# A two-layer diffusion trunk on one core: the order of the first norm and the first weight units is rearranged

## The chip, the cores and the metric

The kernel runs on one core of one Trainium2 chip. The metric is the device time of one execution, in microseconds; lower is better.

## The reference

The program computes a trunk of two layers over 256 latent tokens and 256 context tokens of width 1024. Each layer is a half-step SwiGLU block, a token mixer and a second half-step SwiGLU block. What the change touches is the head of the first block:

```python
def rmsnorm(x, w):
    y = xf * lax.rsqrt(jnp.mean(xf * xf, axis=-1, keepdims=True) + EPS)
    return y * w
def ffn_half(h, mod, k0, norm_w, wg, wu, wd):
    u = modulate(rmsnorm(h, norm_w), mod[:, k0], mod[:, k0 + 1])   # x * (1 + scale) + shift
    y = (silu(u @ wg) * (u @ wu)) @ wd
    return h + 0.5 * mod[:, k0 + 2] * y
mod = silu(c) @ ada_w + ada_b          # shift, scale and gate, for latent and for context
lbs = cumsum(softmax(lower_bounds)) - softmax(lower_bounds)[:, :1]
```

## The kernel before

**Layout.** Channels lie on the 128 partitions in 8 chunks; the 512 tokens (two streams of 256) are columns. Each fp32 product is three products of reduced-precision halves: high times high, high times low, low times high. ScalarE makes the high part of a weight unit (`w_hi`, L946), VectorE the low part (`w_lo`, L1313), and they do the same with the normed chunk u (`u_hi`, L1046; `u_lo`, L1402). A weight unit is 128 x 1024 (512 KB); four slots of `raw` hold units, and SP refills a slot when TensorE has signalled the unit as used (L327).

**What happens in the first 52 us.** Everything here is particular to norm 0 (n == 0).
- Transfers: SP issues c in columns, the residual `h` in four pieces (L314), then the 16 start pieces in four groups (`start_g`, L311) with three weight units between group 0 and group 1 (L317), then a fourth unit and c for later. ScalarE issues `cols` (biases, norm weights, lower bounds, L1254) and the identity (L1255), both on one semaphore.
- ScalarE then runs silu of c into `c_pad` (L1258), the exponent for the lower bounds (L1260) and the first square root of a small tile (`load_sqrt`, L994), each with a table load, and squares h chunk by chunk (L955, L960). VectorE computes `pick` and the lower bounds (L1805 to L1823) and adds the squares (L1378).
- TensorE runs warm-up matmuls (L430, 12 calls, a wait for silu of c, 22 calls; a float32 call shows as two records), then the column totals of the squares (L504, L512), half of start group 0 (L412, eight matmuls), the spread of 1/std over the partitions (L522), the other half, and the columns.
- A start group g multiplies silu of c with a part of ada_w that makes shift and scale of chunks 2g and 2g + 1. Its rows are copied out by ScalarE (`group_out`, L989), turned into columns by TensorE (`start_columns`, L424, eight matmuls) and taken over by VectorE (`start_out`, L1352 to L1354).
- Per chunk d: VectorE scales h (`scaled`, L1395), ScalarE adds the shift and rounds (L1046), VectorE makes u_lo (`low`, L1402).
- TensorE multiplies three weight units side by side (g = 0 to 2, `AHEAD`), chunk by chunk: `first_chunk` for chunk 0 (L534), `abreast` for chunks 1 to 4 (L576, L578, L582), then units one after the other for the rest (L595 to L599). The start groups and columns stand between these products in program order. Unit 3 follows (L392).
- Behind the last u_hi ScalarE loads the silu table, computes `silu_c` (L1053) and then makes unit 3's high part. GpSimd's first loads wait for the last u_hi (L349).

Each engine works its list in program order, so the order of the calls is written out by hand in `norm_total`, `first_chunk`, `abreast` (TensorE) and `norm` (ScalarE and VectorE).

## Time and profile before

| | us |
|---|---|
| median of 3 executions | 1959.3 |
| lowest, highest | 1957.01, 1963.1 |
| the profiled execution, its own time | 1957.31 |
| its span in the profile | 1955.6 |
| mean granted TensorE clock (share of full speed) | 0.997 |

| engine | busy us (share of the span) |
|---|---|
| TensorE, matmuls | 1925.6 (98%) |
| VectorE | 1252.6 (64%) |
| ScalarE | 790.3 (40%) |
| GpSimd | 73.7 (4%) |

Times in the profile are microseconds from the span's start. PE is TensorE (PEld its weight loads), DVE is VectorE, ACT ScalarE, POOL GpSimd, SP SyncE; a q behind a name marks the engine's sequencer issuing a transfer. L and a number is a line of the kernel. A row of the timeline gives start, length, engine, line, operation, what it writes and reads, a count, and in brackets the idle time of the engine before it with what ended it. Rows of one line that follow one another are merged. A matmul's end is modelled, and the next may start before it.

### The profile page before, as it was taken

The numbers are of one execution on the slowest core, as the hardware profiler recorded it, in microseconds if no ns is written. First come the engines' busy times: TensorE is split into PE (matmuls) and PEld (weight loads), VectorE is DVE, ScalarE is ACT, GpSimd is POOL, SyncE is SP. The second block draws the span as 40 slices with busy tenths as digits, with TensorE's granted clock in tenths as the row PEclk, the third lists the DMA queues.
The fourth block names the chain that finished last, engine by engine and source line by source line (L and its number), as shares of the span: only waits on it lengthen the run. The fifth ranks groups of instructions, "written<-read, shape, count | busy, mean of one in ns | idle before, by whom it ended". The sixth has DMA issues, their size and how long they took to land.

```text
span 1955.6 us, 28532 instructions
## 1 busy us (share of the span) xinstructions
PE 1925.6 (98%) x9851; PEld 1637.8 (84%) x9851; DVE 1252.6 (64%) x2029; ACT 790.3 (40%) x1091; POOL 73.7 (4%) x145
## 2 busy tenths in 40 slices
PE   8999999999999999999999999999999998999998
PEld 5888888888888888888888888888888898899997
DVE  5566575766666466657576675756757778576555
ACT  5322222455554323532322354222224676445444
POOL 0000000000000000000000000000100000000000
PEclk9999999999999999999999999999999999999999
DMA  7544544432223343355445434444543333555554
GB/s 286 181 162 160 157 166 161 160 109 96 66 75 114 96 140 108 118 156 187 140 163 174 156 98 157 166 158 139 203 139 124 108 98 108 169 170 184 188 189 150
DMA packets 78682, 287.42 MB, mean 147 GB/s; under 512 B 8904, under 2 KB 9168, under 8 KB 77968
## 3 DMA queue, kind: packets, MB, share of 16 engines
q1 hardware_dynamic: 58464, 212.37, 33.3%
q0 software_dynamic: 19568, 73.35, 11.3%
q8 instruction: 48, 0.79, 0.2%
q10 hardware_dynamic: 576, 0.70, 0.1%
q14 instruction: 26, 0.21, 0.0%
HBM read 285.34 MB, written 1.05 MB: 146 GB/s over the span
## 4 chain that ended last, share of the span: by engine, by line
PE 92%; DVE 3%; DMA 2%; ACT 2%; issue 1%; ACTq 0%; SPq 0%; DVEq 0%
PE bank L392 26%; PE bank L393 26%; PE bank L394 26%; DMA raw<-weights 2%; PE bank L707 2%; PE bank L624 1%; PE bank L625 1%; PE bank L622 1%; PE bank L757 1%; PE bank L763 1%; PE bank L758 1%; ACT w_hi L946 1%; PE bank L872 1%; DVE norm_t L1395 0%; PE bank L582 0%
## 5 line engine op out<-in xcount | busy, mean ns | idle before, releaser
L392 PE MATMUL bank<-u_hi,w_hi 128*128 128x512 f32 (+1 forms) x1824 | 664.4, 364 | 0.2 <-DVE w_lo L1313 0.2
L393 PE MATMUL bank<-u_lo,w_hi 128*128 128x512 f32 (+1 forms) x1824 | 655.3, 359 | 0.0
L394 PE MATMUL bank<-u_hi,w_lo 128*128 128x512 f32 (+1 forms) x1824 | 655.2, 359 | 0.0
L1313 DVE TENSOR_TENSOR w_lo<-raw,w_hi 128x1024 fp32r<-128x1024 f32 x382 | 466.3, 1222 | 249.3 <-ACT w_hi L946 220.3
L946 ACT ACTIVATE w_hi<-raw 128x1024 fp32r<-128x1024 f32 x382 | 402.5, 1055 | 429.5 <-DMA raw<-weights 428.5
L394 PEld LDWEIGHTS bank<-u_hi,w_lo 128*128 128x128 f32 x1824 | 344.8, 189 | 51.4
L392 PEld LDWEIGHTS bank<-u_hi,w_hi 128*128 128x128 f32 x1824 | 344.9, 189 | 51.0 <-issue 0.7
L393 PEld LDWEIGHTS bank<-u_lo,w_hi 128*128 128x128 f32 x1824 | 345.0, 189 | 50.5 <-issue 0.7
L1324 DVE SCALAR_TENSOR_TENSOR junk<-ada_raw,silu_c 128x1024 bf16<-128x1024 f32 x256 | 298.0, 1219 | 0.0
L392 PE MATMUL bank<-hid_hi,w_hi 128*128 128x512 f32 (+1 forms) x680 | 253.8, 373 | 0.0
L394 PE MATMUL bank<-hid_hi,w_lo 128*128 128x512 f32 (+1 forms) x680 | 252.7, 372 | 0.0
L393 PE MATMUL bank<-hid_lo,w_hi 128*128 128x512 f32 (+1 forms) x680 | 252.7, 372 | 0.0
L1070 ACT ACTIVATE silu_t<-bank 128x512 f32<-128x512 f32 (+1 forms) x88 | 47.9, 544 | 354.2 <-PE bank L394 353.1
L1513 DVE TENSOR_TENSOR hid_t<-silu_t,bank 128x512 f32<-128x512 f32 (+1 forms) x88 | 54.6, 621 | 203.4 <-ACT silu_t L1070 202.3
L392 PEld LDWEIGHTS bank<-hid_hi,w_hi 128*128 128x128 f32 x680 | 128.1, 188 | 22.6 <-issue 0.2
L393 PEld LDWEIGHTS bank<-hid_lo,w_hi 128*128 128x128 f32 x680 | 128.1, 188 | 22.2 <-issue 0.2
L394 PEld LDWEIGHTS bank<-hid_hi,w_lo 128*128 128x128 f32 x680 | 128.1, 188 | 22.2
L1485 DVE SCALAR_TENSOR_TENSOR h<-bank,gate_c,h 128x256 f32 (+1 forms) x160 | 70.2, 478 | 68.1 <-PE bank L394 66.9
L357 POOL DMA_DIRECT2D ada_raw<-adaw x126 | 66.5, 528 | 1190.2 <-DVE junk L1324 1190.2
L1517 DVE TENSOR_TENSOR hid_lo<-hid_t,hid_hi 128x512 f32 (+1 forms) x88 | 55.1, 626 | 78.1 <-ACT hid_hi L1072 78.1
L1615 DVE TENSOR_TENSOR S<-S,T 128x256 f32<-128x256 f32 (+1 forms) x192 | 78.5, 464 | 19.4 <-PE bank L698 11.6
L1072 ACT ACTIVATE hid_hi<-hid_t 128x512 f32 (+2 forms) x88 | 51.0, 579 | 71.5 <-DVE hid_t L1513 71.5
(218 smaller groups left out, 1642.1 us busy)
## 6 DMA issues: line engine op xcount, KB each, us to landing
raw<-weights SPq DMA_DIRECT2D x382, 512.0 KB, 3.5
ada_raw<-adaw POOLq DMA_DIRECT2D x128, 512.0 KB, 4.3
start_g<-weights SPq DMA_DIRECT2D x16, 512.0 KB, 15.4
box<-box POOLq DMA_DIRECT2D x4, 1024.0 KB, 7.7
h<-resid SPq DMA_DIRECT2D x4, 512.0 KB, 6.1
silu_c<-c SPq DMA_DIRECT2D x1, 1024.0 KB, 17.4
poolw<-poolw POOLq DMA_DIRECT2D x2, 256.0 KB, 9.8
gate_rows<-gate_dram POOLq DMA_DIRECT2D x1, 512.0 KB, 4.6
```

The lines of the kernel that those rows point to most:

```text
L357: pool.dma_start(ada_raw[:, j, :], adaw[bass.ds(i * 2 + j, 1)].rearrange("a p n -> (a p) n")).then_inc(s_aland[j], 16)
L392: pe.matmul(ps, w_hi[:, slot, k, :], hi(k), start=first, stop=False)
L393: pe.matmul(ps, w_hi[:, slot, k, :], lo(k), start=False, stop=False)
L394: mm = pe.matmul(ps, w_lo[:, slot, k, :], hi(k), start=False, stop=last)
L946: act.activation(view(w_hi, (j % RING) * UNIT, [1, UNIT]), raw[:, j % RING, :], ACT.Copy).then_inc(s_hi, 1)
L1072: act.activation(hid_hi[:, bass.ds(i * 2 + b, 1), 0:nt].rearrange("p a n -> p (a n)"), hid_t[:, b, 0:nt], ACT.Copy).then_inc(s_hid_hi, 1)
L1313: dve.tensor_tensor(view(w_lo, (j % RING) * UNIT, [1, UNIT]), raw[:, j % RING, :], view(w_hi, (j % RING) * UNIT, [1, UNIT]).bitcast(F32), ...
L1324: dve.scalar_tensor_tensor(out=junk[:, s, :], in0=ada_raw[:, j, :], scalar=1.0, in1=silu_c[:, s, :], op0=ALU.mult, op1=ALU.mult, accum_out ...
L1485: ins = dve.scalar_tensor_tensor(out=hd, in0=ps[:, span(s)], scalar=gate_c[:, s, bass.ds(d, 1)], in1=hd, op0=ALU.mult, op1=ALU.add)
L1513: dve.tensor_tensor(hid_t[:, b, 0:nt], silu_t[:, b, 0:nt], bank[2 * b + 1][:, 0:nt], ALU.mult).then_inc(s_up_free, 1)
L1517: dve.tensor_tensor(hid_lo[:, bass.ds(f, 1), 0:nt].rearrange("p a n -> p (a n)"), hid_t[:, b, 0:nt], hid_hi[:, bass.ds(f, 1), 0:nt].rearra ...
L1615: return dve.tensor_tensor(t, t, view(Th, d * ALL + (1 - side) * hb, *cut, [0, hb]), ALU.mult)
```

## The change

All of it lies in norm 0 and the chunks behind it.
- `h`: SP issues two pieces, ScalarE the other two behind `cols` and the identity.
- `cols` and the identity get a semaphore each; VectorE computes the lower bounds ahead of `pick`, and ScalarE's exponent waits for three steps of VectorE instead of four. TensorE waits for `pick` only before columns 0.
- Warm-up: 20 calls instead of 22 behind the wait; 4, 4, 3 and 5 further calls between the totals and the first products.
- Start group 1's first half moves from behind columns 0 to behind the first products; the halves of groups 2 and 3 and columns 2 and 3 move between the products of chunks 1 to 5.
- `first_chunks` takes in chunk 1 and starts with high parts; seven chunks instead of five go side by side.
- ScalarE copies group 0 out ahead of unit 0's high part, groups 1 to 3 at chunks 2, 4 and 6; VectorE makes the low parts of units 0 and 1 later.

The diff, without the two lines that name semaphores (indentation cut):

```diff
@@ -61,7 +61,8 @@
 START_PIECES = 4
 QUARTERS, QUARTER = 4, 32
 GROUP_BANK, COL_BANK = (0, 3, 6, 3), (2, 4, 4, 6)
-WARM_UP, WARM_MORE = 12, 22
+WARM_UP, WARM_MORE = 12, 20
+START_BUSY = (4, 4, 3, 5)
 KEEP_BUSY = (2, 3, 5)
 ROW_BANK = (6, 7, 3, 4)
 LAST_NORM = 3 * NLAYER - 1
@@ -310,7 +312,7 @@
             n = START_PIECES * g + k
             sp.dma_start(start_g[g][k][:], weights[n]).then_inc(s_start[n], 16)
 
-    for k in range(ND // 2):
+    for k in range(2):
         sp.dma_start(h[:, 2 * k:2 * k + 2, :], resid_in[:, 2 * k:2 * k + 2, :]).then_inc(s_hland[k], 16)
     group(0)
     for u in range(AHEAD):
@@ -418,6 +420,8 @@
     def start_columns(g):
 
         pe.wait_ge(s_rows, g + 1)
+        if g == 0:
+            pe.wait_ge(s_pick, 1)
         if g == 2:
             pe.wait_ge(s_colout, 4)
         for t in range(4):
@@ -513,6 +517,7 @@
                                ones[:, 0:1], start=False, stop=True, skip_group_check=True)
             mm.then_inc(s_ssq, 1)
         if n == 0:
+            warm(bank[1], START_BUSY[0])
             start_group(0, range(2))
 
         keep_busy(n, KEEP_BUSY[1])
@@ -522,39 +527,66 @@
             pe.matmul(bank[5 + 2 * s][:, 0:TOK], ones[:], view(diag, s * TOK, [1, TOK]), start=True, stop=True
                       ).then_inc(s_bc, 1)
         if n == 0:
+            warm(bank[1], START_BUSY[1])
             start_group(0, range(2, 4))
+            warm(bank[1], START_BUSY[2])
             start_columns(0)
-            start_group(1, range(2))
+            warm(bank[1], START_BUSY[3])
         keep_busy(n, KEEP_BUSY[2])
         residual_rows(n, 9, 16)
 
-    def first_chunk():
-
-        def product(g, w, u, cells, start=False):
-            return pe.matmul(bank[g][:, cells], w[:, g, 0, :], u[:, 0, cells], start=start, stop=False,
+    def first_chunks():
+
+        def product(g, k, w, u, cells, start=False):
+            return pe.matmul(bank[g][:, cells], w[:, g, k, :], u[:, k, cells], start=start, stop=False,
                              skip_group_check=True)
 
+        whole = slice(0, ALL)
         pe.wait_ge(s_colout, 2)
         for s in streams(ALL):
             pe.wait_ge(s_uhi if s else s_ufirst, 1)
             for g in range(AHEAD):
                 pe.wait_ge(s_hi, g + 1)
-                product(g, w_hi, u_hi, span(s), start=(s == 0))
+                product(g, 0, w_hi, u_hi, span(s), start=(s == 0))
         pe.wait_ge(s_ulo, 1)
         for g in range(AHEAD):
-            product(g, w_hi, u_lo, slice(0, ALL))
+            product(g, 0, w_hi, u_lo, whole)
+        start_group(1, range(2))
+        pe.wait_ge(s_lo, 1)
+        product(0, 0, w_lo, u_hi, whole)
+        pe.wait_ge(s_uhi, 2)
+        for g in range(AHEAD):
+            product(g, 1, w_hi, u_hi, whole)
         start_group(1, range(2, 4))
         for g in range(AHEAD):
             pe.wait_ge(s_lo, g + 1)
-            product(g, w_lo, u_hi, slice(0, ALL))
+            for k in range(int(g == 0), 2):
+                product(g, k, w_lo, u_hi, whole)
         start_columns(1)
+        pe.wait_ge(s_ulo, 2)
+        for g in range(AHEAD):
+            mm = product(g, 1, w_hi, u_lo, whole)
+        mm.then_inc(s_used, START)
+        start_group(2, range(2))
+
+    def start_between(k):
+
+        if k == 2:
+            start_group(2, range(2, 4))
+        if k == 3:
+            start_columns(2)
+        if k == 4:
+            start_group(3, range(2, 4))
+        if k == 5:
+            start_columns(3)
 
     def abreast(nt, unit, n_norm):
 
         at = u_count(n_norm)
         side_by_side = 5 if nt == ALL else 4
         if n_norm == 0:
-            first_chunk()
+            side_by_side = ND - 1
+            first_chunks()
         else:
             for g in range(AHEAD):
                 pe.wait_ge(s_lo, unit - START + g)
@@ -568,7 +600,7 @@
                               stop=False, skip_group_check=True)
                     pe.matmul(bank[g][:, span(s)], w_lo[:, g, 0, :], u_hi[:, 0, span(s)], start=False,
                               stop=False, skip_group_check=True)
-        for k in range(int(n_norm == 0), side_by_side):
+        for k in range(0 if n_norm else 2, side_by_side):
             pe.wait_ge(s_uhi, at + k + 1)
             for g in range(AHEAD):
                 if k == 0 and nt == ALL:
@@ -577,18 +609,14 @@
                           skip_group_check=True)
                 pe.matmul(bank[g][:, 0:nt], w_lo[:, g, k, :], u_hi[:, k, 0:nt], start=False, stop=False,
                           skip_group_check=True)
+            if n_norm == 0:
+                start_between(k)
             pe.wait_ge(s_ulo, at + k + 1)
             for g in range(AHEAD):
                 mm = pe.matmul(bank[g][:, 0:nt], w_hi[:, g, k, :], u_lo[:, k, 0:nt], start=False, stop=False,
                                skip_group_check=True)
-            if n_norm == 0 and k == 1:
-                mm.then_inc(s_used, START)
-                start_group(2, range(4))
-            if n_norm == 0 and k == 2:
-                start_columns(2)
-                start_group(3, range(4))
             if n_norm == 0 and k == 3:
-                start_columns(3)
+                start_group(3, range(2))
         for g in range(AHEAD):
             for k in range(side_by_side, ND):
                 pe.wait_ge(s_ulo, at + k + 1)
@@ -923,8 +951,7 @@
     warm(bank[7], WARM_UP)
     pe.wait_ge(s_silu_c, 1)
     warm(bank[7], WARM_MORE)
-    pe.wait_ge(s_load, 32)
-    pe.wait_ge(s_pick, 1)
+    pe.wait_ge(s_ident, 16)
     n_norm = 0
     for layer in range(NLAYER):
         ffn(layer, 0, n_norm)
@@ -1011,8 +1038,8 @@
             rows_out(0)
             rows_out(1)
         if n == 0:
+            group_out(0)
             split_next(START, None, 0)
-            group_out(0)
             split_next(START, None, 1)
         def high(s, d):
             act.wait_ge(s_nt, 2 * ND * n + 4 * s + d + 1)
@@ -1035,12 +1062,8 @@
                 split_next(mix_base(n // 3), None, AHEAD - 1)
             if n == 0 and d == 1:
                 split_next(START, None, 2)
-            if n == 0 and d == 2:
-                group_out(1)
-            if n == 0 and d == 3:
-                group_out(2)
-            if n == 0 and d == 5:
-                group_out(3)
+            if n == 0 and d in (2, 4, 6):
+                group_out(d // 2)
             for s in streams(nt):
                 act.wait_ge(s_nt, 2 * ND * n + 2 * d + (s + 1) * 2 * TOK // nt)
                 ins = act.activation(u_hi[:, d, span(s)], norm_t[:, d % 4, span(s)], ACT.Identity,
@@ -1252,11 +1275,13 @@
             square(n_norm + 1, d, res_count(layer, 0) + len(PARTS) * ND)
 
     act.dma_start(cols[:], cols_in).then_inc(s_load, 16)
-    act.dma_start(ident[:], ident_in).then_inc(s_load, 16)
+    act.dma_start(ident[:], ident_in).then_inc(s_ident, 16)
+    for k in range(2, ND // 2):
+        act.dma_start(h[:, 2 * k:2 * k + 2, :], resid_in[:, 2 * k:2 * k + 2, :]).then_inc(s_hland[k], 16)
     act.wait_ge(s_ccland, 16)
     act.wait_ge(s_pad, 1)
     act.activation(c_pad[:, :, 0:2], c_cols[:], ACT.Silu).then_inc(s_silu_c, 1)
-    act.wait_ge(s_chain, 2 + NLAYER)
+    act.wait_ge(s_chain, 1 + NLAYER)
     act.activation(lb_e[:, 1, :], lb_e[:, 0, :], ACT.Exp).then_inc(s_silu_c, 1)
     act.wait_ge(s_const, 2)
     load_sqrt()
@@ -1406,12 +1431,12 @@
             ins.then_inc(s_ulo, 1)
 
         if n == 0:
-            split_lo(START, None, 0)
             start_out(0)
             scaled(0)
-            split_lo(START, None, 1)
+            split_lo(START, None, 0)
             low(0)
             scaled(1)
+            split_lo(START, None, 1)
             split_lo(START, None, 2)
             low(1)
             for d in range(2, ND):
@@ -1801,10 +1826,7 @@
     dve.memset(gate_c[:], 0.0).then_inc(s_mg, 2)
     dve.memset(lb[:], 0.0).then_inc(s_ada, 2)
 
-    dve.wait_ge(s_load, 32)
-    link(dve.tensor_tensor(picks[:], view(ident, 0, [QUARTER, 2], [1, 2]),
-                           view(ident, 2 * QUARTER, [QUARTER, 2], [1, 2]), ALU.add))
-    dve.tensor_tensor(pick[:], picks[:, 0, :], picks[:, 1, :], ALU.add).then_inc(s_pick, 1)
+    dve.wait_ge(s_load, 16)
     low = lambda l: view(cols, C_LB + l * NH, [NLAYER * NH, 2], [1, NH])
     cell = lambda t, l: view(lb_e, t * NLAYER * 2 * NH + l * NH, [NLAYER * NH, 2], [1, NH])
     one = lambda t: view(lb_e, t * NLAYER * 2 * NH, [NH, 2], [1, NH])
@@ -1823,6 +1845,10 @@
     link(dve.scalar_tensor_tensor(
         out=cols[:, C_ADAB + ND:C_ADAB + 2 * ND], in0=cols[:, C_ADAB + ND:C_ADAB + 2 * ND], scalar=1.0,
         in1=cols[:, C_NORM:C_NORM + ND], op0=ALU.add, op1=ALU.mult))
+    dve.wait_ge(s_ident, 16)
+    link(dve.tensor_tensor(picks[:], view(ident, 0, [QUARTER, 2], [1, 2]),
+                           view(ident, 2 * QUARTER, [QUARTER, 2], [1, 2]), ALU.add))
+    dve.tensor_tensor(pick[:], picks[:, 0, :], picks[:, 1, :], ALU.add).then_inc(s_pick, 1)
     for d in range(ND):
         add_squares(0, d)
     n_norm = 0
```

## Rows read from the trace of the kernel before

**Rows 1.** The page, part 4: the chain that ended last, by engine.
```profile
PE 92%; DVE 3%; DMA 2%; ACT 2%; issue 1%; ACTq 0%; SPq 0%; DVEq 0%
```

**Rows 2.** Windows: window, its length, busy us of each engine (x instructions), granted clock, DMA share, GB/s.
```profile
16.50:19.90 3.40, 3.40 (x13) 1.32 (x12) 2.22 (x5) 1.21 (x2) 0.00 (x0) 0.50 1.04 418
...
1552.50:1555.90 3.40, 3.40 (x10) 2.62 (x9) 2.93 (x7) 1.19 (x5) 0.00 (x0) 0.50 0.00 0
```

**Rows 3.** Timeline, all engines, 0 to 10 us: start, length, engine line op.
```profile
1.33 0.45 ACTq L1255 DMA_DIRECT2D ident<-ident  x1
1.87 1.28 ACT L1258 ACT_TABLE_LOAD   x1 [1.87 <-POOL c_pad L345]
...
5.90 0.16 DVE L1805 TENSOR_TENSOR picks<-ident 128x4 f32<-128x4 f32 x1 [4.79 <-DMA ident<-ident]
...
7.00 1.28 ACT L994 ACT_TABLE_LOAD   x1
...
8.53 0.63 ACT L955 ACTIVATE sq_sum<-h 128x512 f32<-128x512 f32 x1
```

**Rows 4.** Transfers by line, 0 to 25 us: count, KB each, median us from issue to landing.
```profile
cols<-cols ACTq DMA_DIRECT2D x1, 112.0 KB, 2.1
```

**Rows 5.** Tile h, its loads: durations in ns; first and last start, time to landing in us.
```profile
L314 SPq DMA_DIRECT2D h<-resid x4: 424/428/432, 1.3 to 2.7; - x4
...
DMA to landing us min/median/max: 4.4/6.1/7.2
```

**Rows 6.** Timeline, all engines, 14.5 to 25 us.
```profile
14.60 1.02 PE L504 MATMUL bank<-ones,sq_sum 128*128 128x1 f32 x8 [3.18 <-DVE sq_sum L1378]
...
18.32 1.89 PE L522 MATMUL bank<-diag,ones 128*128 128x256 f32 x4
20.13 1.07 PE L412 MATMUL bank<-start_g,c_pad 128*32 128x512 f32 x8
...
23.01 0.16 DVE L1352 TENSOR_TENSOR shift_c<-bank,cols 128x4 f32<-128x4 f32 x1 [3.98 <-PE bank L424]
...
24.75 0.47 PE L534 MATMUL bank<-u_hi,w_hi 128*128 128x256 f32 x2 [0.78 <-ACT u_hi L1046]
24.80 1.04 ACT L946 ACTIVATE w_hi<-raw 128x1024 fp32r<-128x1024 f32 x1
```

**Rows 7.** Timeline, all engines, 27 to 38 us.
```profile
27.25 1.06 PE L412 MATMUL bank<-start_g,c_pad 128*32 128x512 f32 x8
...
29.05 1.04 PE L424 MATMUL bank<-pick,start_rows 128*128 128x2 f32 x8
...
29.95 0.48 PE L576 MATMUL bank<-u_hi,w_hi 128*128 128x512 f32 x1
...
30.13 0.17 DVE L1352 TENSOR_TENSOR shift_c<-bank,cols 128x4 f32<-128x4 f32 x1 [1.15 <-PE bank L424]
...
32.21 1.92 PE L412 MATMUL bank<-start_g,c_pad 128*32 128x512 f32 x16
...
37.23 0.16 DVE L1352 TENSOR_TENSOR shift_c<-bank,cols 128x4 f32<-128x4 f32 x1 [0.73 <-PE bank L424]
```

**Rows 8.** Timeline, all engines, 42 to 52.3 us.
```profile
42.20 0.15 DVE L1352 TENSOR_TENSOR shift_c<-bank,cols 128x4 f32<-128x4 f32 x1
...
43.17 0.91 ACT L1046 ACTIVATE u_hi<-norm_t,shift_c 128x256 fp32r<-128x256 f32 x2 [1.80 <-DVE norm_t L1395]
...
45.43 0.91 ACT L1046 ACTIVATE u_hi<-norm_t,shift_c 128x256 fp32r<-128x256 f32 x2 [1.34 <-DVE norm_t L1395]
...
46.35 1.28 ACT L1053 ACT_TABLE_LOAD   x1
46.37 0.88 DVE L1402 SCALAR_TENSOR_TENSOR u_lo<-norm_t,shift_c,u_hi 128x256 fp32r<-128x256 f32 x2 [0.58 <-ACT u_hi L1046]
...
50.54 1.22 DVE L1313 TENSOR_TENSOR w_lo<-raw,w_hi 128x1024 fp32r<-128x1024 f32 x1 [3.29 <-ACT w_hi L946]
...
52.20 0.39 PE L392 MATMUL bank<-u_hi,w_hi 128*128 128x512 f32 x1
```

More of the change, by code:

```diff
@@ L214, in program @@
         s_ada = sem("ada_done")
-        s_load = sem("start_landed")
+        s_load = sem("columns_landed")
+        s_ident = sem("identity_landed")
         s_hland = [sem(f"residual_landed{k}") for k in range(ND // 2)]
```

## The prediction

> **What bounds the kernel now.** I read the chain that ended last first. TensorE holds 92% of it [rows 1]: the kernel is a line of matmuls, and a change to the start counts only by the moment from which TensorE never waits again. The timeline gives that moment: the matmul at 52.20 us, the first of weight unit 3 [rows 8]. All behind it is untouched, so the result is how far that matmul moves, and I follow the start step by step up to it. TensorE is idle for 3.2 us ahead of 14.60 and then runs the norm's totals, matmuls of one column [rows 6]. The windows show the clock: from 16.5 to 19.9 the granted clock is 0.50, that is 1.2 instead of 2.4 GHz [rows 2]. The columns of shift and scale come out of TensorE in four groups; VectorE takes them over at 23.01, 30.13, 37.23 and 42.20 [rows 6 to 8]. Call these s0 to s3. A pair of u chunks can't begin before its s.
>
> **Constants, tables, squares.** ScalarE now issues two h transfers after ident's, at 0.45 each (ident: 1.33, 0.45) [rows 3], so its first table load begins near 2.75 instead of 1.87. That load takes 1.28 and silu of c 0.22, so c is ready near 4.3; TensorE waits for it behind its first 12 warm-up calls, which last until about then (24 records of the 68, at half clock until 6.2), so nothing is lost. The load for the exponent runs to 5.56. The exponent no longer waits for ident: VectorE's work on the bounds had begun only at 5.90, when ident was there [rows 3], and now needs cols alone, there at 3.0 (issued at 0.88, 2.1 to landing [rows 4]), long before 5.56. So the exponent ends at 5.79 and the sqrt load starts at 5.80 instead of 7.00 [rows 3]. The first square moves from 8.53 to 7.33, 1.20 earlier [rows 3], and with it the squares and adds behind it, which nothing else holds. Of the added waits, ident on TensorE and VectorE is over at 5.9 and costs nothing. The later pick additions fit between VectorE's bound operations and the first add (done near 8.1, first add at 8.58). h: the four pieces land between 5.7 (1.3 + 4.4) and 9.9 (2.7 + 7.2) [rows 5]. The bytes until the last one are now shared with the first weight piece, some 1.25 us more at the 418 GB/s of the windows [rows 2], so it lands between 9.9 and 11.3; its square is due at 11.8. The cost is zero, covered by the squares of the earlier pieces; if ScalarE's queue gets less than its turn, each 1.25 us of further lateness costs up to that, and this is the upper bound I keep. From the earlier issue itself I take no gain: squares waited for the table, not for h. SP's queue is two issues shorter, and the weight pieces behind it keep their bytes. The last of them had been multiplied for columns 3 by 42.20 [rows 8]; the new order comes to it no sooner, so no start piece is waited for. Totals: 14.60 becomes 13.40.
>
> **Fillers.** Eight records of 128 loaded columns take 0.9 (the first totals, 14.60, 1.02 with the last one's tail) [rows 6]; that is the nearest row for a filler, two records a call. Four calls before group 0's first half and four before its second are on the path: 0.9 each. The three and five further calls lie in waits for ScalarE's copy and for the first u. Two warm-up calls fewer only end the fillers 0.45 earlier. From 13.40 at full clock: totals 1.8, fillers 0.9, half group 1.0 (27.25, 1.06 to its end [rows 7]), spread at full clock 0.9 (1.8 at half clock, 18.32 to 20.13 [rows 6]), fillers 0.9, half group 1.07 to its end: 20.0. From the end of that group to s0 it was 23.01 - 21.20 = 1.81 [rows 6], so **s0 = 21.8**, 1.2 earlier. The fillers (1.8) eat just what the faster clock gives (0.85 on the half group, 0.9 on the spread).
>
> **First chunks.** The first product moves from 24.75 to 23.56 [rows 6]; the third high part holds the rest as before: it is made at 24.80 to 25.84, behind the first u_hi [rows 6], and moves with s0 to 24.65. Behind it before: products, a half group (27.25), three low products, columns (29.05), s1 = 30.13 [rows 7]. Now TensorE has also the half group that had stood right behind columns 0, in idle time (1.0) and, between, six products of chunk 1 (0.23 each, 1.4) with two more switches between kinds of matmul (0.1 to 0.2 each). From 24.70: remaining high products 0.58, u_lo three 0.78, half group 1.0, four products 1.1, half group 1.0, five products 1.26, columns' start at 30.43, end 31.47: **s1 = 31.5**, 1.4 late. VectorE has the first low part moved in behind the first u: from s0, columns 0.46, four steps of 0.79 (norm and u_lo of two chunks) and three low parts at 1.14 make 28.9 (a low part is 1.22 long [rows 8], the next may start 0.08 before its end). So TensorE decides. The added waits of this stretch, for chunk 1's u_hi (26.4) and u_lo (28.9), are over when TensorE comes to them; queued behind them are group 1's second half and all later columns, which is why an order of TensorE's own counts here and the bytes don't: group 1 was multiplied at 27.25 before.
>
> **The pairs.** From an s, VectorE and ScalarE take for the first chunk 1.89 to u_hi and 2.79 to u_lo, for the second 4.15 and 5.05 (42.20 to 44.08, 46.34 and 47.25) [rows 8], and could begin the next pair after 4.97. Before, columns 3 came out in time: s3 - s2 is those 4.97. Now columns 2 stand behind the high and low products of chunk 3 and columns 3 behind those of chunk 5, and between two columns TensorE has 18 products, two half groups and the columns. By rows: nine products with their switch 2.26 (29.95 to 32.21), half groups 1.0 each, columns 0.90 (29.05 to 29.95) [rows 7]; with the switches of the new order 7.5, and 0.24 of waiting for u_hi: 7.76. So **s2 = 39.3, s3 = 47.0**, against 37.23 and 42.20. The lower bound is the dependence alone: u_hi of the pair's second chunk 4.15, six products 1.6, columns 1.1, in all 6.9 a pair, which gives s3 = 45.3.
>
> **The end of the start.** From s3, chunk 7's u_hi is complete at +4.15 = 51.2. Behind it on ScalarE stand the silu table load, silu_c and then unit 3's high part, and on VectorE its low part, which starts 50.54 - 46.35 = 4.2 after the load and takes 1.22 [rows 8]: 56.6. TensorE itself is through chunk 7 at 54.3 (u_lo at 52.1, nine products), so unit 3, which had 0.44 of slack (51.76 against 52.20), becomes the wait, 2.3 us of it. Start of unit 3: 52.20 to 56.6, **+4.4** (+2.7 with the lower bound for s3). Unit 4 is requested after g = 0's last product: now with the other two, 1.4 before chunk 7's end instead of 3.7, but unit 3's delay covers it. GpSimd's first loads wait for the last u_hi too and move 4.8; VectorE first needs them near 62, a unit after this.
>
> Sum: 1957.31 + 4.4 = 1961.7 for an execution like the profiled one, whose span is 1955.6. The median shown, 1959.3, is 2.0 above that execution; **1963.7** against it. A measurement of this kernel can tell about 0.3%, 5.9 us, from no change.
>
> **The clock weighed.** The rows show the first fall after 3.2 us without matmuls and the light totals [rows 6]; a second fall, at 1552.5, shows that less may do [rows 2]. This second one is of a stage that the change doesn't touch.
>
> The Trainium skill, "TensorE: Matmul & The Clock Gate", section "The HAM clock gate (the 'warmup' mystery)", says that the engine's activity releases the throttle and its absence brings it back, at moments not tied to the kernel's start. By that rule the fillers could save the fall, and the time would be that of the sum; a fall could also come where TensorE newly waits, at 54 to 56.
>
> From the rows alone: each fall costs 1.7 us, half of its 3.4. With none in the start the sum is +4.4, with the old one kept +6.1.
>
> **Rivals.** (a) Slower: the clock still falls after the idle time, now 11.0 to 13.4, for as long as before. Fillers, spread and half group then run at half clock: s0 is 23.5, 1.7 later, and all behind it, +6.1, 1965.4; the same 1.7 is due if it falls in the new waits instead, and with both +7.8, 1967.1. It decides against me from 5.9 on. For it: 2.4 us idle and 1.8 of light matmuls are left. Against: fillers right behind, and other executions of the kernel before must have met such falls too. 0.3. (b) h's last piece arrives over 1 us later than due: +1 to +1.6, 1965. Its bytes speak against it: 0.07. (c) The new order binds less than I count, with s3 at the dependence's bound: +2.7, 1962.0, 0.13. (d) The early gain survives because the columns are not late: -1.2, 1958.1. The in-order queue speaks against it: 0.05, and even this is no 0.3%. Faster by 5.9 would need more than the 1.2 and the clock's 1.7 together. (e) The forecast, +4.4: 0.45.
>
> **Numbers.** Range 1959.0 to 1967.5: from (c) less the 3 us by which single executions differ, to (a) with two falls. Slower by over 0.3%: most of (a), half of (b) and the upper end of (e): 0.35. Within: 0.6. Faster: 0.05.
>
> **What the changed profile would show.** First square near 7.3, totals near 13.4. s0 to s3 near 21.8, 31.5, 39.3 and 47.0. No idle time of TensorE ahead of the late columns, but VectorE waiting for them, longest at s3. ScalarE's last u_hi near 51.2, unit 3's low part near 55.4, TensorE idle for about 2 us before it. An s3 near 42, or unit 3 starting by 53, would make the forecast wrong; a granted clock of 0.50 behind 13.4 is rival (a).

## The result, and the profile after

The changed kernel takes 1963.7 us (median of 21 executions, 1961.0 to 1968.2), the kernel before 1959.2 us beside it (21, 1954.0 to 1965.6). The ratio is 1.0026, 95% interval 1.0018 to 1.0035: 4.5 us slower in the medians. That lies within the 0.3% bound, but the interval stands clear of 1: the change made the kernel slower by a little. Its profiled execution took 1966.71 us with a span of 1965.0 and a mean granted clock of 0.995; that of before had 1957.31, 1955.6 and 0.997. The two profiled executions are thus 9.4 us apart, and half of that has to be explained by something else than the order of the work.

The chain that ended last, by engine (page, part 4), after:

```profile
PE 92%; DVE 3%; ACT 2%; DMA 2%; issue 1%; SPq 0%; ACTq 0%; DVEq 0%
```

As before [rows 1] the kernel is a line of matmuls. Timeline of ScalarE and its queue, 0 to 15 us, after (start, length, engine line op), to be laid beside [rows 3]:

```profile
1.81 0.94 ACTq L1280 DMA_DIRECT2D h<-resid  x2
2.83 1.28 ACT L1283 ACT_TABLE_LOAD   x1 [2.83 <-issue]
...
5.89 1.28 ACT L1021 ACT_TABLE_LOAD   x1
7.18 0.20 ACT L1021 ACTIVATE sqrt_junk<-eps_c 128x1 f32<-128x1 f32 x1
7.42 0.63 ACT L982 ACTIVATE sq_sum<-h 128x512 f32<-128x512 f32 x1
```

The first square stands at 7.42 instead of 8.53. The issue of two transfers, 0.94, stands ahead of the first table load. Tile h, after, its landing times in us (compare [rows 5]):

```profile
DMA to landing us min/median/max: 4.4/6.6/8.8
```

The last piece is later than before, but it lands by 11.1 (issued near 2.3) and its square begins at 11.80. Timeline of TensorE, 12 to 27 us, after (compare [rows 6]):

```profile
13.42 1.84 PE L508 MATMUL bank<-ones,sq_sum 128*128 128x1 f32 x8 [2.38 <-DVE sq_sum L1403]
...
16.83 2.05 PE L434 MATMUL bank<-ones 128*128 128x128 f32 x8
18.81 1.64 PE L414 MATMUL bank<-start_g,c_pad 128*32 128x512 f32 x8
20.38 1.13 PE L527 MATMUL bank<-diag,ones 128*128 128x256 f32 x4
21.35 1.05 PE L434 MATMUL bank<-ones 128*128 128x128 f32 x8
22.34 1.06 PE L414 MATMUL bank<-start_g,c_pad 128*32 128x512 f32 x8
```

Eight filler records take 2.05 in the one row and 1.05 in the other: the first ran at half clock. The totals come 1.18 sooner than the 14.60 of before. The clock fell at 13.2, still in the idle time ahead of the totals, and rose at 20.0; the first filler ran at 16.83. Windows, after (window, its length, busy us of PE, PEld, DVE, ACT, POOL with their instructions, granted clock, DMA share, GB/s; compare [rows 2]):

```profile
13.30:20.00 6.70, 6.58 (x32) 5.40 (x32) 1.18 (x4) 0.52 (x2) 0.00 (x0) 0.50 1.03 417
61.10:64.40 3.30, 3.30 (x9) 2.56 (x8) 1.76 (x2) 1.97 (x3) 0.00 (x0) 0.50 0.94 385
1149.00:1157.00 8.00, 7.72 (x35) 7.37 (x36) 5.94 (x14) 3.49 (x10) 0.00 (x0) 0.57 0.16 56
```

Two of the stretches at 0.50 last 6.8 us and one 3.4, where before had two of 3.4. Timeline of VectorE, 20 to 61 us, after (compare [rows 6 to 8]): the four takings of the columns, and unit 3's low part.

```profile
25.21 0.16 DVE L1377 TENSOR_TENSOR shift_c<-bank,cols 128x4 f32<-128x4 f32 x1 [7.28 <-PE bank L428]
...
34.82 0.17 DVE L1377 TENSOR_TENSOR shift_c<-bank,cols 128x4 f32<-128x4 f32 x1 [2.51 <-PE bank L428]
...
42.52 0.16 DVE L1377 TENSOR_TENSOR shift_c<-bank,cols 128x4 f32<-128x4 f32 x1 [2.65 <-PE bank L428]
...
50.23 0.16 DVE L1377 TENSOR_TENSOR shift_c<-bank,cols 128x4 f32<-128x4 f32 x1 [2.67 <-PE bank L428]
...
58.56 1.22 DVE L1338 TENSOR_TENSOR w_lo<-raw,w_hi 128x1024 fp32r<-128x1024 f32 x1 [3.29 <-ACT w_hi L973]
```

Before, VectorE found columns 3 ready; now it stands idle over 2.5 us ahead of each of s1, s2 and s3. ScalarE and TensorE at the end of the start, after, two timelines of 50 to 61 us (compare [rows 8]):

```profile
53.45 0.91 ACT L1069 ACTIVATE u_hi<-norm_t,shift_c 128x256 fp32r<-128x256 f32 x2 [1.34 <-DVE norm_t L1420]
54.38 1.28 ACT L1076 ACT_TABLE_LOAD   x1
55.67 1.92 ACT L1076 ACTIVATE silu_c<-silu_c 128x2048 f32<-128x2048 f32 x1
57.50 1.04 ACT L973 ACTIVATE w_hi<-raw 128x1024 fp32r<-128x1024 f32 x1
```

```profile
52.17 0.50 PE L608 MATMUL bank<-u_hi,w_hi 128*128 128x512 f32 x1 [1.17 <-ACT u_hi L1069]
...
55.33 0.50 PE L623 MATMUL bank<-u_hi,w_hi 128*128 128x512 f32 x1 [0.82 <-DVE u_lo L1427]
...
57.28 0.39 PE L627 MATMUL bank<-u_lo,w_hi 128*128 128x512 f32 x1
59.84 0.50 PE L394 MATMUL bank<-u_hi,w_hi 128*128 128x512 f32 x1 [2.17 <-DVE w_lo L1338]
```

TensorE has finished chunk 7 and waits 2.17 us for a low part that stands behind the table load, silu_c and the high part. Unit 3 begins at 59.84 instead of 52.20, 7.6 later.

**The account of the 9.4 us** between the two profiled executions: 7.6 at unit 3, in which the clock of both starts is contained. Behind it, after loses half of 3.4 and of 6.8 to the clock and before half of 3.4, +3.4. And some waits for VectorE in the attention are shorter. The view of TensorE's waits (total us, times, longest) has two groups that differ most, of before and then of after:

```profile
PE bank L689 <- DVE S L1615: 2.0, 2, 1.7
...
PE bank L872 <- DVE pv L1726: 1.2, 1, 1.2
```

```profile
PE bank L900 <- DVE pv L1751: 0.8, 1, 0.8
PE bank L717 <- DVE S L1640: 0.6, 2, 0.3
```

They give 1.8 back; 7.6 + 3.4 - 1.8 = 9.2 of the 9.4. All groups of waits from 62 us on that the view lists come to 14.1 before and 12.7 after, 1.4 less, and with that the sum is 9.6. This piece seems to belong to the execution and not to the change: the wait for S was 2.0 before, 0.8 in e3 and 0.6 in e4, and 0.6 after, 2.1 in e5 and 1.0 in e10.

### The profile page after: what moved, and what is told of

Read it like the earlier page. It is cut to its first block, busy times and chain, and to the rows that moved or that the text cites. A ratio compares the mean times of both kernels' runs of the same rounds, so it can differ in the third digit from the quotient of the medians.

```text
span 1965.0 us, 28589 instructions
## 1 busy us (share of the span) xinstructions
PE 1935.2 (98%) x9879; PEld 1645.4 (84%) x9879; DVE 1252.4 (64%) x2029; ACT 790.7 (40%) x1091; POOL 73.7 (4%) x145
## 3 DMA queue, kind: packets, MB, share of 16 engines
HBM read 285.34 MB, written 1.05 MB: 146 GB/s over the span
## 4 chain that ended last, share of the span: by engine, by line
PE 92%; DVE 3%; ACT 2%; DMA 2%; issue 1%; SPq 0%; ACTq 0%; DVEq 0%
PE bank L394 26%; PE bank L395 26%; PE bank L396 26%; PE bank L735 2%; DMA raw<-weights 1%; PE bank L650 1%; PE bank L652 1%; PE bank L653 1%; PE bank L785 1%; PE bank L791 1%; ACT w_hi L973 1%; PE bank L786 1%; PE bank L900 1%; DVE S L1640 0%; PE bank L608 0%
## 5 line engine op out<-in xcount | busy, mean ns | idle before, releaser
L1640 DVE TENSOR_TENSOR S<-S,T 128x256 f32<-128x256 f32 (+1 forms) x192 | 78.6, 464 | 19.6 <-PE bank L726 11.6
## 6 DMA issues: line engine op xcount, KB each, us to landing
start_g<-weights SPq DMA_DIRECT2D x16, 512.0 KB, 15.7
silu_c<-c SPq DMA_DIRECT2D x1, 1024.0 KB, 16.5
```

What stands on the lines that cost most here:

```text
L1640: return dve.tensor_tensor(t, t, view(Th, d * ALL + (1 - side) * hb, *cut, [0, hb]), ALU.mult)
```

## The experiments

Each position is from the profile of the run named. Every run was measured beside the kernel before, and its ratio is to that: 1960.9 us for e1, e2, e5 and e7, 1958.8 for e3, e4, e6 and e8, 1959.2 for e10 to e12. The runs that change the fillers or the warm-up change only matmuls whose results nothing reads.

### e1: the silu behind unit 3's high part

Against after; ScalarE makes unit 3's high part first, and VectorE waits for silu_c only where it uses it.

```diff
-                if n == 0:
-                    act.wait_ge(s_cland, 16)
-                    act.activation(silu_c[:], silu_c[:], ACT.Silu).then_inc(s_silu_c, 1)
...
                             split_next(base, i, 2 * b + AHEAD)
+                            if n_norm == 0 and part == 0 and b == 0 and isinstance(i, int):
+                                act.wait_ge(s_cland, 16)
+                                act.activation(silu_c[:], silu_c[:], ACT.Silu).then_inc(s_silu_c, 1)
```

> The changed kernel, with unit 3's high part ahead of the silu table load and silu_c on ScalarE (VectorE waits for silu_c only ahead of its first use). Nothing is left out. Theory: the 2.2 us that TensorE waits ahead of unit 3 (57.67 to 59.84 in the profile of the changed kernel) come from this order, so unit 3 starts right behind chunk 7, at s1 + 22.9 instead of s1 + 25.0 (s1 is where VectorE takes over columns 1, 34.82 there). But unit 4 is then asked for no sooner (its refill goes out behind g = 0's last product), so a wait of about 1.5 us takes its place ahead of unit 4: 0.7 us faster than the changed kernel in all. Rival: unit 4 is in time and the whole 2.2 us are gained. Second rival: unit 3's low part was not the reason, and nothing moves.

Measured: 1963.4 us, ratio 1.0013 (1.0000 to 1.0026). Unit 3 starts at 57.59 without a wait, 22.7 behind s1; after had 25.0. But unit 4 now waits. Timelines of e1's ScalarE and TensorE around it:

```profile
59.84 0.63 ACT L1095 ACTIVATE hid_hi<-hid_t 128x512 fp32r<-128x512 f32 x1 [0.76 <-DVE hid_t L1537]
62.66 1.06 ACT L973 ACTIVATE w_hi<-raw 128x1024 fp32r<-128x1024 f32 x1 [2.18 <-DMA raw<-weights]
```

```profile
65.02 0.68 PE L394 MATMUL bank<-u_hi,w_hi 128*128 128x512 f32 x1 [1.83 <-DVE w_lo L1338]
```

The order on ScalarE did make the 2.2 us wait. Behind it stands a transfer: unit 4's bytes go into a buffer that comes free only with the last product of the units that run side by side (they were requested at 56.54), and ScalarE waits 2.18 for them. Two things made them late. The request stands only 1.05 ahead of unit 3, where before had 3.75 (request at 48.45). And GpSimd had asked for its first loads, 1472 KB, at 54.73, ahead of it. e7 and e8 take away one each, below. Unit 4 starts 30.1 behind s1, against 30.6 in e6 and e10, which have the change's order and no stretch at half clock behind unit 3's start. So 0.5 of 2.3 is left: removing one late producer uncovers the next.

### e2: groups 2 and 3 and their columns where they were

Against after; group 2 whole behind chunk 1, columns 2 and group 3 behind chunk 2, columns 3 behind chunk 3, all behind a chunk's last products, with ScalarE's copies to match.

```diff
-                start_group(2, range(2))
+                start_group(2, range(4))
...
                 if k == 2:
-                    start_group(2, range(2, 4))
-                if k == 3:
                     start_columns(2)
-                if k == 4:
-                    start_group(3, range(2, 4))
-                if k == 5:
+                    start_group(3, range(4))
+                if k == 3:
                     start_columns(3)
```

> The changed kernel, with start groups 2 and 3 and columns 2 and 3 at the places of the kernel before (behind chunks 1, 2 and 3), and ScalarE's copies of these groups too. Theory: from s1 on the pairs come as before, s2 - s1 = 7.1 and s3 - s2 = 5.0 instead of 7.7 and 7.7, so unit 3's low part is ready 3.4 us sooner; TensorE itself needs 20.5 us of work from s1 to chunk 7's end, so unit 3 starts at s1 + 21.6 instead of s1 + 25.0. 3.1 to 3.4 us faster than the changed kernel. Rival: TensorE's own work is what spaces the columns, and moving them changes the order of the work only: under 1 us.

Measured: 1959.7 us, ratio 0.9995 (0.9982 to 1.0008). Timeline of VectorE, e2, s1 to s3, and of TensorE, unit 3:

```profile
33.41 0.16 DVE L1372 TENSOR_TENSOR shift_c<-bank,cols 128x4 f32<-128x4 f32 x1 [2.50 <-PE bank L428]
...
39.13 0.16 DVE L1372 TENSOR_TENSOR shift_c<-bank,cols 128x4 f32<-128x4 f32 x1 [0.67 <-PE bank L428]
...
44.09 0.15 DVE L1372 TENSOR_TENSOR shift_c<-bank,cols 128x4 f32<-128x4 f32 x1
```

```profile
53.71 0.50 PE L394 MATMUL bank<-u_hi,w_hi 128*128 128x512 f32 x1 [1.38 <-DVE w_lo L1333]
```

The pairs are 5.7 and 5.0 apart instead of 7.7 and 7.7, and unit 3 comes 20.3 behind s1 instead of 25.0: **the late columns cost 4.7 us**, the largest piece of the change. The expectation was too small since it took the whole 7.1 of before from s1 to s2 [rows 6, 7]; chunk 1's high and low products now stand ahead of s1, so only 5.7 is left. The ratio differs from after's by 0.0031, 6 us; this execution's clock fell once in the start (3.4), after's twice as long.

TensorE is through chunk 7 at 52.33, 8.2 us behind s3. The kernel before needed 10.0 (42.20 to 52.20), with the same 5.0 from s2 to s3. This is what seven chunks side by side give; e7 takes it away again.

### e5: no fillers

```diff
-START_BUSY = (4, 4, 3, 5)
+START_BUSY = (0, 0, 0, 0)
```

> The changed kernel without the 4, 4, 3 and 5 filler calls. Theory: the first eight calls are on the path to s0 (16.83 to 18.81 and 21.35 to 22.34 in the profile, 3.0 us there, 1.8 at full clock), and they did not prevent the fall of the clock, which comes from the idle time ahead of the totals: s0 comes 1.8 to 3.0 us sooner and the kernel is 1.8 to 3 us faster than the changed one. Rival: the fillers end the half-clock stretch sooner or keep a second one away, so that without them the clock stays at 0.50 for longer and the time is the same or up to 1.7 us more.

Measured: 1965.2 us, ratio 1.0027 (1.0014 to 1.0040): the same time as after, so the gain that was expected did not come, and the rival did. Windows of e5:

```profile
14.90:21.60 6.70, 6.53 (x24) 2.29 (x24) 1.18 (x4) 0.63 (x3) 0.00 (x0) 0.50 1.03 418
25.20:31.90 6.70, 6.27 (x21) 3.25 (x20) 5.15 (x9) 1.78 (x3) 0.00 (x0) 0.50 1.03 418
```

s0 is at 23.24, 1.97 sooner than after with an equally long stretch at half clock ahead of it: the fillers on the path cost 1.9 to 2.0, my 1.8 of full-clock rows. But a second stretch came, behind an idle time of 1.78 us at 24.98 where after has only 0.56, and s1 (35.44) and unit 3 (60.46) are 0.6 later than after's. This is one execution, but the clocks of the others agree. The mean granted clock was 0.9947 over e5's 12 executions, 0.9970 or more over those of e1, e2 and e7 on the same chip, and 0.9951 for before beside them. So the fillers raise the clock, and what that gives is about what they cost. Which of them do it was not tested.

### e7: silu, columns and breadth undone together

Against after: e1 and e2, and five chunks side by side.

```diff
-            side_by_side = ND - 1
+            side_by_side = 5
```

> The changed kernel with silu_c behind unit 3's high part, start groups 2 and 3 with their columns at the places of the kernel before, and five chunks side by side instead of seven. What is left of the change is the head up to s1. Theory: no wait ahead of unit 3 or unit 4; unit 3 starts at s1 + 20.5 to 21, and the kernel is 4.2 us faster than the changed one, so as fast as before within 0.5 us. Rival: the loss sits ahead of s1 (fillers, group 1's first half moved into the work), and 2 us or more of it stay.

Measured: 1958.8 us, ratio 0.9993 (0.9979 to 1.0006). Unit 3 starts 20.66 behind s1 with no wait, and unit 4 is in time (61.0). That comes from the five chunks: unit 0 ends ahead of units 1 and 2 again, and unit 4 is requested at 51.82, 3.75 ahead of unit 3. But the same five chunks cost what the silu gave. Unit 3 is no sooner behind s1 than in e2 (20.3), though e2 still had the silu's wait of 1.38. Behind s3 it stands at 9.98, as before. TensorE, e7, waiting for chunk 7:

```profile
50.68 0.50 PE L618 MATMUL bank<-u_hi,w_hi 128*128 128x512 f32 x1 [1.28 <-DVE u_lo L1422]
```

So **seven side by side is worth 1.8 us** (8.2 behind s3 in e2 and 8.1 in e8, against 10.0 here and before), the one part of the new order that pays; in the changed kernel the silu's wait hid it. Unit 3 is at 55.57, 3.4 later than before's; the start of this execution held 6.8 us at half clock and before's 3.4, which is 1.7 of it. So 1.7 of structure is left, all of it ahead of s2: the 9.6 from s0 to s1 instead of 7.1, and the fillers' 1.8, less what the head and the nearer columns 2 give. The median hides it, which is taken up under the clock, below.

### e3: the head of the change alone

Against before: h from two queues, a semaphore each for cols and the identity, bounds ahead of pick.

```diff
-    for k in range(ND // 2):
+    for k in range(2):
         sp.dma_start(h[:, 2 * k:2 * k + 2, :], ...)
...
+            for k in range(2, ND // 2):
+                act.dma_start(h[:, 2 * k:2 * k + 2, :], ...)
...
-        act.wait_ge(s_chain, 2 + NLAYER)
+        act.wait_ge(s_chain, 1 + NLAYER)
```

> The kernel before, with the change's head alone: h issued half by SP and half by ScalarE, a semaphore each for cols and the identity, the lower bounds ahead of pick, the exponent one step sooner. Order of TensorE's work, fillers and copies as before. Theory: first square near 7.4 and totals near 13.4 instead of 14.60, and everything up to unit 3 moves with it, 1.1 to 1.2 us, so the kernel is 1 us faster than before, if the clock falls as it did. Rival: the clock's fall moves with or eats it, and nothing is seen; or the weight pieces are waited for once the start is 1.2 us sooner (group 1's first half, behind columns 0, at 21.7, its piece landed at 22.2).

Measured: 1958.2 us, ratio 0.9994 (0.9982 to 1.0006). Totals at 13.41, s0 to s3 at 21.79, 28.91, 36.03 and 41.00, unit 3 at 50.99: each 1.2 sooner than before. The head gives what was forecast in the profile, and 0.6 of it in the median, and the interval of the ratio holds 1.

### e4: before with a longer warm-up

```diff
-WARM_UP, WARM_MORE = 12, 22
+WARM_UP, WARM_MORE = 12, 36
```

> The kernel before, with 36 instead of 22 warm-up calls behind the wait for silu of c (14 more at 0.22 us), so that TensorE works until the totals. Nothing else. Theory: the clock falls at 16.5 because of the idle time ahead of the totals, so it stays at full speed here, half group 0, the spread and all behind them come 1.7 us sooner, and the kernel is 1.7 us or more faster than before. Rival: the light totals alone make it fall, and only the calls that run past 14.6 show, as a loss.

Measured: 1956.7 us, ratio 0.9993 (0.9982 to 1.0004). Window of e4 behind the totals:

```profile
15.00:20.00 5.00, 4.85 (x36) 2.70 (x36) 2.32 (x5) 1.55 (x4) 0.00 (x0) 1.00 1.02 415
```

No fall in the start; s0 at 21.66, unit 3 at 50.87, 1.33 sooner, though the totals themselves begin 0.28 later than before's. The interval of the ratio holds 1, so the time does not show the gain by itself. The profiled execution had no gain either, 1957.09 us: its clock fell twice later on, at 1140 and 1553.

### e6: all of h on SP

Against after; the two loops of e3 as they were, the rest of the change kept.

```diff
-    for k in range(2):
+    for k in range(ND // 2):
         sp.dma_start(h[:, 2 * k:2 * k + 2, :], ...)
```

> The changed kernel, with all of h issued by SP as before. Theory: no square waits for h; what the two issues on ScalarE do is to put off its first table load from 1.9 to 2.8, so without them the first square comes at 6.5 instead of 7.4 and the totals at 12.6 instead of 13.4, and the kernel is 0.9 us faster than the changed one, less what the clock makes of 0.9 us. Rival: h's first piece and the second (5.7 and 7.5 in the kernel before) hold the squares, and the totals come no sooner than with two queues.

Measured: 1962.0 us, ratio 1.0018 (1.0009 to 1.0027). Timeline of ScalarE, e6, and tile h's landing:

```profile
1.87 1.28 ACT L1281 ACT_TABLE_LOAD   x1 [1.87 <-POOL c_pad L347]
...
6.46 0.63 ACT L982 ACTIVATE sq_sum<-h 128x512 f32<-128x512 f32 x1
```

```profile
DMA to landing us min/median/max: 4.4/5.7/6.9
```

First square and totals come 0.96 sooner than after's, and the last piece of h lands sooner too. So the second queue costs 0.96: two issues ahead of the table load that ScalarE's work begins with. The time differs by 1.6 us in the ratio, with the intervals overlapping. The clock fell twice in this start, for 3.4 us each, at 15.7 and at 49.8. The second fall shows nothing at unit 3, which starts 25.0 behind s1 as in after: it lay just ahead of waits of TensorE, of which the one for chunk 7's u_lo (0.82 in after) is gone and the one ahead of unit 3 shrank to 1.73.

### e10: after with a longer warm-up

```diff
-WARM_UP, WARM_MORE = 12, 20
+WARM_UP, WARM_MORE = 12, 31
```

> The changed kernel, with 31 instead of 20 warm-up calls behind the wait, so that TensorE works until the totals at 13.4. Theory: the granted clock stays at full speed through the start, s0 is 21.8, s1 31.5, s2 39.3, s3 47.0, the low part of unit 3 ends at 56.6: the times that the prediction gave for a start without a fall, so 1.7 to 3.4 us sooner than in the profile of the changed kernel, and 1 to 2 us faster in the median. Rival: the light totals make the clock fall anyway, and s0 stays at 23.5 or later.

Measured: 1961.6 us, ratio 1.0014 (1.0005 to 1.0023). Window of e10:

```profile
15.60:18.90 3.30, 3.30 (x16) 1.41 (x15) 0.74 (x3) 0.04 (x1) 0.00 (x0) 0.50 1.03 413
```

Only 0.45 us of idle time is left ahead of the totals, and the clock fell all the same, right behind the totals of one column: s0 is at 23.66. From s0 on all is as in after: 9.62 to s1, 7.71, 7.69, and 9.62 to unit 3 at 58.30. So the expected times did not come. The median is 2.1 us under after's all the same, and the intervals overlap.

### e8: a version that beats both

The change's constants and bounds are kept. h goes from SP, the warm-up lasts to the totals, groups 2 and 3 stand as before, group 1 whole behind the first chunk's u_lo with columns 1 after three low products, silu_c behind unit 3, and GpSimd's first loads wait until the products of the first three units are done.

```diff
-WARM_UP, WARM_MORE = 12, 20
-START_BUSY = (4, 4, 3, 5)
+WARM_UP, WARM_MORE = 12, 29
+START_BUSY = (0, 0, 3, 7)
...
+            pool.wait_ge(s_used, START + AHEAD)
...
-                start_group(1, range(2))
-                pe.wait_ge(s_lo, 1)
-                product(0, 0, w_lo, u_hi, whole)
-                pe.wait_ge(s_uhi, 2)
-                for g in range(AHEAD):
-                    product(g, 1, w_hi, u_hi, whole)
-                start_group(1, range(2, 4))
+                start_group(1, range(4))
```

> A kernel meant to beat both: the change's constants and tables, h from SP alone, 29 warm-up calls, fillers only in the two waits (0, 0, 3, 7), group 1 as a whole behind the first products with columns 1 right behind three low products, groups 2 and 3 and their columns where the kernel before had them, seven chunks abreast, unit 3's high part ahead of silu_c, GpSimd's first loads behind the refills of the three slots. Theory: totals at 12.6, no fall of the clock, s0 near 19.4, s1 near 27.5, s3 near 39.6, unit 3 near 48 and unit 4 in time: 4 us faster than before. Rival: the weight pieces bound it (group 1's last one lands near 24.6, group 3's near 34.6) or the clock falls all the same: 0 to 2 us faster.

Measured: **1950.6 us** (6 executions, 1950.25 to 1951.47), ratio 0.9961 (0.9949 to 0.9973): 7.6 us under before, about 12.7 under after. Window of e8, and the one idle time of TensorE between the warm-up and unit 3 that its timeline shows:

```profile
12.60:20.00 7.40, 7.40 (x60) 5.28 (x59) 1.75 (x8) 2.99 (x5) 0.00 (x0) 1.00 1.03 417
```

```profile
22.16 0.74 PE L542 MATMUL bank<-u_hi,w_hi 128*128 128x256 f32 x4 [0.67 <-ACT w_hi L966]
```

s0 to s3 are at 19.27, 27.64, 34.75 and 39.71, unit 3 at 47.78 without a wait and unit 4 in time. Unit 4 was requested as late as in e1, 1.0 ahead of unit 3, but now ahead of GpSimd's loads (46.77 against 48.58), and its high part began 3.6 us behind the request, where e1 had needed 6.1. The start is 4.4 shorter than before's, and 1.7 of that is before's own stretch at half clock. By an estimate the rest is clock too: the six executions have a mean granted clock of 0.9985, before has 0.9957, and at about 1.8 us per 0.001 (below) that is 5.0, which with the 2.7 of structure makes 7.7, about the 7.6 measured. A fit at equal clock, as below, gives 3.8 for the structure, so up to 1.1 of it stays open.

### e11 and e12: two parts of e8 undone

e11 has WARM_MORE 18 instead of 29; e12 has silu_c ahead of unit 3 again.

```diff
-WARM_UP, WARM_MORE = 12, 29
+WARM_UP, WARM_MORE = 12, 18
```

> The fastest kernel so far (the one meant to beat both), with 18 instead of 29 warm-up calls. Theory: TensorE is then idle for 2.4 us more ahead of the totals, the clock falls for 3.4 or 6.8 us and the time rises by 1.7 to 3.4 us and scatters more (the other kernels scatter over 5 to 12 us, this one over 1.2). Rival: the warm-up calls are worth nothing there, since the fillers and the dense order behind them keep the clock, and it stays within 0.5 us.

Measured: 1955.6 us (1953.6 to 1957.7), ratio 0.9977 (0.9966 to 0.9988), so about 3.1 over e8 by the ratios (5.0 by the medians). Its warm-up leaves 2.18 us of idle time ahead of the totals, s0 is 3.2 and unit 3 2.8 later than in e8. Window of e11:

```profile
12.60:19.30 6.70, 6.70 (x28) 4.64 (x28) 1.18 (x4) 0.52 (x2) 0.00 (x0) 0.50 1.03 420
```

> The fastest kernel so far, with silu_c back ahead of unit 3's high part. Theory: chunk 7 is done 8.1 us behind s3 there, and the low part of unit 3 would end 9.6 us behind s3, so TensorE waits 1.5 us ahead of unit 3, and the kernel is 1.5 us slower. Rival: unit 4 or 5 is the next thing late without it, so that the order of silu_c is worth less than 0.5 us.

Measured: 1952.9 us (1952.3 to 1953.9), ratio 0.9965 (0.9952 to 0.9979). Window of e12, and TensorE at unit 3:

```profile
14.70:18.10 3.40, 3.40 (x16) 1.38 (x12) 0.68 (x3) 0.00 (x0) 0.00 (x0) 0.50 1.02 413
```

```profile
50.50 0.50 PE L395 MATMUL bank<-u_hi,w_hi 128*128 128x512 f32 x1 [1.38 <-DVE w_lo L1329]
```

Unit 3 comes 9.61 behind s3 against e8's 8.07: the silu's place costs 1.5 here, where nothing else is late. In the ratios the two kernels differ by 0.8 us only, with the intervals overlapping (2.3 by the medians). e12 has e8's very head, and yet its clock fell at 14.7 in the execution profiled. There its 82 warm-up records had ended 0.33 us ahead of the totals, where e8's had reached them. The clock goes with it: from 4 to 6 us the profile has 18 warm-up records in e12 and 13 in e8, so in e12 they had come to full clock about 1 us sooner. Whether a fixed number of warm-up calls reaches the totals thus differs from one execution to the next.

## Why the prediction was right, and where its step failed

The time was predicted as 1963.7 and measured as 1963.7. The steps, in order:

- **Head, 1.2 sooner: right.** First square 7.42 for 7.33, totals 13.42 for 13.40, the last h piece within its bound; e3 shows it alone. That the second queue brings nothing was said; e6 shows that it takes 0.96. The Trainium skill, "DMA: Bandwidth & Descriptors", section "Issuing engines are not separate DMA queues", says that transfers started by several engines end on the same 16 DMA engines and interleave, so that a second issuing engine saves issue time alone. The trace agrees: from 3 to 11 us the share of the DMA engines is 0.96 with two queues and 0.99 with one (e6), and the last piece took 8.8 us with two and 6.9 with one.
- **Fillers 1.8: right** (e5: 1.9 to 2.0).
- **s0 = 21.8: wrong, and this is the step that failed.** It was 25.21, exactly half of the 6.8 us at 0.50 later. I held that the fillers behind the totals would keep the clock. In the profiled execution it fell at 13.2, before the first filler had run, and stayed down for 6.8 us where the old fall had lasted 3.4; in e10 it fell with only 0.45 us of idle time ahead. This is rival (a), and with the stretch at 61.0, behind the waits of 54 to 59, the larger of its two forms. That form's 1967.1 is near the profiled execution's 1966.7 by luck: it was counted from the median 1959.3, and from the profiled 1957.31 it would be 1965.1. The start lost one half of 3.4 more than rival (a) had, and a third stretch, at 1150, cost 3.4, against which before had 1.7 at 1552.
- **s1 = s0 + 9.7, s2 and s3 7.76 apart, unit 3 9.6 behind s3, 2.3 us of waiting: all right.** Measured 9.61, 7.70, 7.71, 9.61 and 2.17. e2 and e1 show the causes one by one: the order of TensorE's own queue for 4.7, ScalarE's silu for the wait. The prediction used the gain of seven side by side, with TensorE through chunk 7 at s3 + 7.3 (measured 57.67 - 50.23 = 7.44), but never named it as one; it is 1.8 (e2, e7).
- **+4.4 plus 2.0: the number right by luck, its two terms not.** A +4.4 without a fall in the start set against a before with one is +6.1 at an equal clock; the profiles give 7.6 - 1.7 = 5.9 at unit 3. And the 2.0 by which before's median lay above its profiled execution was before's own clock in other executions, which the changed kernel need not share. The granted clocks of the executions show both. Before, over the 85 executions beside the experiments (for the 21 beside the changed kernel no clock is on record), took 1965.2 us at a mean clock of 0.993, 1959.7 at 0.995, 1957.4 (24 of them) at 0.997 and 1955.2 (10) at 0.998: about 2 us per 0.001. After took 1967.7 (4) at 0.995, 1965.0 (6) at 0.996, 1963.1 (6) at 0.997 and 1962.4 (4) at 0.998. At these four levels it is 8.0, 5.7, 5.7 and 7.1 slower; the clock is given in steps of 0.001, that is of 2 us, so single levels scatter. One slope fitted through all 106 executions is 1.7 us per 0.001, and after then stands 6.4 over before (standard error 0.3): the +6.1 of the steps. Its mean clock over 21 executions is 0.9966, before's 0.9957; the 0.0009 gives back 1.6 to 1.7. So 6.1 - 1.7 = 4.4, which met my 4.4 by the two offsetting. The fillers are what raises the mean clock: without them it falls to 0.9947 (e5). Where in the kernel it does so stays open, since only one execution of each is profiled.
- The experiments tell the same. e7's executions at 0.997 take 1959.1, 1.7 over before's, which its median hides. Fitted in the same way against before, e7 is 1.9 slower, e2 1.9 slower and e3 1.4 faster; their profiles give 1.7, 1.5 and 1.2.

The Trainium skill, "TensorE: Matmul & The Clock Gate", section "The HAM clock gate (the 'warmup' mystery)", says that absence of activity brings the throttle back at moments not tied to the kernel's start. The trace agrees: e8 and e12 run the same program up to unit 3's high part, and one profile has no fall in the start, the other one at 14.7.

**Rivals.** (b) did not happen: no square waited for h. (c) and (d) neither: s3 stood at my 7.7 a pair, not at the dependence's 6.9. (a) held for the profiled execution and its steps. Its 1965.4 was not the median, though at an equal clock its +6.1 is the right size.

## What to carry to other kernels

An engine's in-order queue decides when a small producer's result is there: two columns of 0.9 us each, placed two chunks late among products that TensorE could do at any time, cost 4.7 us, while the 1.2 us won ahead of them went into the fillers. When one late producer is removed, look for the next behind it before counting the gain (e1: 0.5 of 2.3). Look also for a gain that the late producer hides (seven side by side: 1.8). And when two kernels differ by a few us and the clock can fall, compare executions with equal granted clock. Matmuls that keep TensorE busy right up to light work were worth 3.1 us in e8 against e11, and the same in e4 and e10 was not clear of the noise; those behind the light work cost what they gave.

## What the runs showed of the hardware

The clock of TensorE falls in some executions of a program and not in others. A stretch at 0.50 in which TensorE has work costs half its length (s0 in after: 3.4 of 6.8); one that lay ahead of waits cost nothing at unit 3 (e6, 49.8 to 53.2).

Eleven of the thirteen profiles have idle time of TensorE ahead of the totals, and each has a fall in the start:

| | idle ahead of the totals, us | totals begin | clock falls | for |
|---|---|---|---|---|
| e5 | 3.23 | 13.41 | 14.8 | 6.8 |
| before | 3.18 | 14.60 | 16.5 | 3.4 |
| e2 | 2.87 | 13.55 | 15.9 | 3.4 |
| after | 2.38 | 13.42 | 13.2 | 6.8 |
| e3 | 2.28 | 13.41 | 15.9 | 3.4 |
| e11 | 2.18 | 12.47 | 12.6 | 6.8 |
| e1 | 2.00 | 13.41 | 14.0 | 6.8 |
| e7 | 1.91 | 13.41 | 14.1 | 6.8 |
| e6 | 1.85 | 12.46 | 15.7 | 3.4 |
| e10 | 0.45 | 13.42 | 15.5 | 3.4 |
| e12 | 0.33 | 12.45 | 14.7 | 3.4 |
| e4, e8 | none | 14.88, 12.57 | no fall | |

In e4 and e8 the same one-column matmuls ran. That a few tenths of a microsecond ahead of light work went with a fall was not expected. With only two profiles without idle time, and the warm-up's own change to full clock at another time in each execution, it is no rule yet. The length of a fall did not follow the idle time: 6.8 us behind 1.91 and 3.4 behind 3.18. All stretches at 0.50 between the warm-up and the last 7 us of a kernel were 3.4 or 6.8 us long.

The scatter of the times is smallest in e8: 1.2 us over 6 executions, against 11.6 over 21 of before, 7.7 over 12 of e4, 4.1 over 11 of e11 and 2.4 over 11 of e10. e4 had no fall in the start of its profile and e10 had one, so the start alone does not set it.
